# A fifth place for expert weights, with three experts asked for in routing and two when the first rows are gathered

### What does this kernel compute?

```python
D_MODEL, SEQ = 1024, 1024
N_EXPERTS, TOP_K, D_EXPERT = 64, 2, 256

def hierarchical_moe(h, w_router_group, w_router_expert, w_gate, w_up, w_down):
    ...
    expert_id = (g_idx[:, None] * EXPERTS_PER_GROUP + top_i).reshape(-1).astype(jnp.int32)
    order = jnp.argsort(expert_id)
    tok = order // TOP_K
    xs = ht[tok]
    group_sizes = jnp.zeros((N_EXPERTS,), jnp.int32).at[expert_id].add(1)
    gate = lax.ragged_dot(xs, w_gate, group_sizes)
    up = lax.ragged_dot(xs, w_up, group_sizes)
    y = lax.ragged_dot((jax.nn.silu(gate) * up).astype(xs.dtype), w_down, group_sizes)
    y = y * weights[order].astype(y.dtype)[:, None]
    out = jnp.zeros_like(ht).at[tok].add(y)
    return out.reshape(b, s, d)
```

### Which lines change?

The weights have five places in place of four. Four of them are there during routing, as before, and three are filled then. The fifth is allocated in `run_experts`, after the scratch memory of routing is released. Experts four and five (numbers 3 and 4) are asked for there, when the index columns of the first two gathers have been copied.

```diff
-SLOTS = 4
+SLOTS = 5
+EARLY = 3
...
         for p in places:
-            self.gate.append(p[:, 0:KT * D_EXPERT].rearrange("p (k n) -> p k n", k=KT))
...
+            self.add_place(p)
...
+
+    def add_place(self, p):
+        self.gate.append(p[:, 0:KT * D_EXPERT].rearrange("p (k n) -> p k n", k=KT))
+        self.up.append(p[:, KT * D_EXPERT:2 * KT * D_EXPERT].rearrange("p (k n) -> p k n", k=KT))
+        self.down.append(p[:, 2 * KT * D_EXPERT:2 * KT * D_EXPERT + 2 * D].rearrange("p (k n) -> p k n", k=2))
...
             sp.wait_ge(order_ready, 1)
-            for i in range(SLOTS):
+            for i in range(EARLY):
                 expert = experts.number(sp, slice(i, i + 1))
...
     with ExitStack() as mem:
+        experts.add_place(c.sb(mem, f"expert_{SLOTS - 1}", [P, 3 * KT * D_EXPERT])[:, :])
...
             def gate_up(i):
                 s, n = i % SLOTS, i // SLOTS
-                sp.wait_ge(first_used[s], n)
+                if n:
+                    sp.wait_ge(first_used[s], n)
...
             def down(i):
                 s, n = i % SLOTS, i // SLOTS
-                sp.wait_ge(down_used[s], n)
+                if n:
+                    sp.wait_ge(down_used[s], n)
...
             released = [[i + SLOTS for i in unit if i + SLOTS < UNITS[LAST][0]] for unit in UNITS]
+            sp.wait_ge(idx_ready, 2)
+            for i in range(EARLY, SLOTS):
+                gate_up(i)
+                down(i)
             for i in released[0]:
                 gate_up(i)
...
-                places += [c.sb(ex, f"expert_{i}", [P, wide])[:, :] for i in range(1, SLOTS)]
+                places += [c.sb(ex, f"expert_{i}", [P, wide])[:, :] for i in range(1, SLOTS - 1)]
```

More of the change, by code:

```diff
@@ L2362, in __init__ @@
         for p in places:
-            self.gate.append(p[:, 0:KT * D_EXPERT].rearrange("p (k n) -> p k n", k=KT))
-            self.up.append(p[:, KT * D_EXPERT:2 * KT * D_EXPERT].rearrange("p (k n) -> p k n", k=KT))
-            self.down.append(p[:, 2 * KT * D_EXPERT:2 * KT * D_EXPERT + 2 * D].rearrange("p (k n) -> p k n", k=2))
+            self.add_place(p)
         self.xg = c.sb(mem, "ex_x", [P, 2, D])
         self.table = c.sb(mem, "ex_table", [1, COUNT_AT + 1], I32)
+    def add_place(self, p):
+        self.gate.append(p[:, 0:KT * D_EXPERT].rearrange("p (k n) -> p k n", k=KT))
+        self.up.append(p[:, KT * D_EXPERT:2 * KT * D_EXPERT].rearrange("p (k n) -> p k n", k=KT))
+        self.down.append(p[:, 2 * KT * D_EXPERT:2 * KT * D_EXPERT + 2 * D].rearrange("p (k n) -> p k n", k=2))
     def number(self, eng, at):
@@ L2678, in run_experts @@
         TAIL = halves(LAST)
-        VISITS = N_EXPERTS // SLOTS
         @block.sync
```

### Where does the old version spend its time?

The page is one execution under the profiler, slowest core; times in us unless marked ns, Lnnn a source line. Parts: engine busy times, 40 slices in busy tenths (PEclk is TensorE's granted clock), DMA queues, the critical chain, the costliest instruction groups (busy, mean ns, idle before and its releaser), DMA issues. The chain is left out here.

```text
span 3346.1 us, 42393 instructions
## 1 busy us (share of the span) xinstructions
PE 2961.7 (89%) x17384; PEld 2237.1 (67%) x17384; DVE 1329.3 (40%) x2355; ACT 586.2 (18%) x1388; POOL 345.7 (10%) x511
## 2 busy tenths in 40 slices
PE   5988788999999999999999899898996948888883
PEld 4855566567777788888888788777875825455541
DVE  4645555822224442434343563553534431111114
ACT  2213214810000210100000341332011101111111
POOL 1011131000000100000000100442002101111112
PEclk8989899999999999999999899999998969999997
DMA  3100012011112111111111431001111148999995
GB/s 122 51 13 1 1 38 82 29 55 41 45 51 95 38 51 51 38 55 46 51 51 51 97 44 26 2 2 39 51 29 64 75 183 359 413 404 407 404 380 233
DMA packets 127057, 356.81 MB, mean 107 GB/s; under 512 B 14089, under 2 KB 58377, under 8 KB 109457
## 3 DMA queue, kind: packets, MB, share of 16 engines
q1 hardware_dynamic: 114320, 335.96, 27.8%
q0 software_dynamic: 10512, 16.80, 1.3%
q10 hardware_dynamic: 2032, 1.35, 0.1%
HBM read 343.18 MB, written 31.46 MB: 112 GB/s over the span
## 5 line engine op out<-in xcount | busy, mean ns | idle before, releaser
L427 PE MATMUL banks<-hT_upper,split_weights 128*128 128x512 f32 x2304 | 746.7, 401 | 14.8 <-PEq L193 8.3
L427 PEld LDWEIGHTS banks<-hT_upper,split_weights 128*128 128x128 f32 x2304 | 436.3, 189 | 117.5 <-issue 22.0
L418 PE MATMUL banks<-split_weights,hT_upper 128*128 128x512 f32 x1536 | 485.2, 397 | 22.6 <-DVE hT_lower L136 9.1
L427 PE MATMUL banks<-hT_lower,split_weights 128*128 128x512 f32 x1152 | 451.6, 392 | 0.0
L418 PEld LDWEIGHTS banks<-split_weights,hT_upper 128*128 128x128 f32 x1536 | 292.4, 192 | 86.1 <-issue 18.8
L418 PE MATMUL banks<-split_weights,uT_upper 128*128 128x512 f32 x1024 | 315.6, 389 | 0.0
L418 PE MATMUL banks<-split_weights,hT_lower 128*128 128x512 f32 x768 | 304.0, 396 | 0.0
L2769 PE MATMUL banks<-expert,ex_xT 128*64 128x256 f32 (+1 forms) x1536 | 253.2, 403 | 41.7 <-DMA expert<-in_w_up 22.7
L427 PEld LDWEIGHTS banks<-hT_lower,split_weights 128*128 128x128 f32 x1152 | 218.2, 189 | 55.1 <-issue 11.2
L2769 PEld LDWEIGHTS banks<-expert,ex_xT 128*64 128x64 f32 (+1 forms) x1536 | 160.5, 149 | 90.9 <-issue 55.1
L418 PEld LDWEIGHTS banks<-split_weights,uT_upper 128*128 128x128 f32 x1024 | 191.9, 188 | 39.7
(11 more groups left out here) (455 smaller groups left out, 3825.5 us busy)
## 6 DMA issues: line engine op xcount, KB each, us to landing
expert<-in_w_gate SPq DMA_DIRECT2D x48, 1024.0 KB, 11.5
expert<-in_w_up SPq DMA_DIRECT2D x48, 1024.0 KB, 18.2
expert<-in_w_down SPq DMA_DIRECT2D x48, 1024.0 KB, 20.9
raw_weights<-in_w_in SPq DMA_DIRECT2D x38, 1024.0 KB, 5.3
raw_weights<-in_w_up SPq DMA_DIRECT2D x16, 1024.0 KB, 5.3
raw_weights<-in_w_down SPq DMA_DIRECT2D x16, 1024.0 KB, 5.0
hT<-in_w_gate SPq DMA_DIRECT2D x16, 1024.0 KB, 10.1
hT<-in_w_up SPq DMA_DIRECT2D x16, 1024.0 KB, 16.7
```

Source lines behind the costliest of these rows:

```text
L418: last = pe.matmul(bank, acts[x][:, r * KT // 2 + k, m * P:(m + 1) * P].bitcast(F32R), w[y][:, k, :].bitcast(F32R), start=(r == 0 and k == ...
L427: last = pe.matmul(out, w[x][:, k, c0:c0 + P].bitcast(F32R), acts[y][:, k, t0:t0 + nt].bitcast(F32R), start=(k == 0 and x == y), stop=(k = ...
```

### How fast was the old version?

| what | before |
|---|---|
| time, median of 3 runs | 3342.12 us (3340.7 to 3346.53) |
| profiled execution, its own time | 3347.92 us |
| its span in the profile | 3346.1 us |
| granted TensorE clock, mean | 0.945 |
| TensorE (PE) busy | 2961.7 us, 89% |
| VectorE (DVE) busy | 1329.3 us, 40% |
| moved by the DMA engines | 356.81 MB |
| transfers of expert weights | 192 of 1 MB, the first asked for at 2722.70 us |
| PE idle for rows or weights in the expert phase | 12.2 us for rows, 48.3 us for weights |

### Did it help?

The kernel needs nearly the same time, 0.19% less.

The changed kernel takes 3339.24 us, median of 22 runs; the kernel before takes 3345.81 us, median of 22 runs beside it (its first three runs alone had a median of 3342.12). The ratio is 0.9981, with a 95% interval of 0.9975 to 0.9987: 6.4 us faster (4.3 to 8.4). The forecast gain was 14 us. Each kernel had one run far off (8041 and 10036 us), which the ratio leaves out.

A forecast was written before the change was run, and what follows sets the result against it. The prediction took the expert phase to be bound by its weight transfers, except for a hole at the start. Hole -12, handover +1, later gaps -3, the rest only shifted: 14 us off 3342.1, so 3328 us, 8 in 10 between 3319 and 3337.

The forecast's parts named there:

- third term: Later in the expert phase: the fifth place should also close some of the small later gaps, -3 us.
- last one: End of the phase: PE's last units and the combining of rows are only shifted, no time gained or lost.
- the phase is bound by its transfers: Middle of the expert phase: DMA share 1.01 at 406 GB/s, so what delays a transfer delays the end; PE idles inside.
- the hole closes: Start of the expert phase: five experts plus two gathers keep the engines busy until about 2765, -12 us.
- the handover: Near 2747, where experts four and five are asked for behind the first three: a little is lost, +1 us.
- milder rival: Gathers still land late, PE runs no earlier and its own units eat part of the gain: about 3336 us; no chance given.
- The rival named for the other side: Over the 500 us phase, more requests in flight lower 406 GB/s by 4%, costing 20 us: 3348 us; slower given 0.04.

### Why was the prediction half right?

**The main cause of the measured outcome.** The change closes a hole in the stream of expert weights at the start of the phase. In the 42 us from 20 to 62 us after the first request, the DMA engines lacked 12.5 us of work before and 2.2 us after. The weights of expert 61, the last that TensorE waits for, then land 9.2 us sooner (529.0 us after the first request against 538.2). TensorE's last two units give 2.8 us of that back at a lower clock, so the phase is 6.5 us shorter; the timed runs say 6.4 us (4.3 to 8.4). The prediction had a gain of 14 us, and 3328 us with a range of 3319 to 3337; the kernel takes 3339.24. Of these 11 us, 3.7 are the base: the prediction subtracts from 3342.12 us, the median of three runs, and the median of 22 is 3345.81. The other 7.5 are the gain, which was forecast more than twice too large: its third term, later gaps, brought nothing, and its last one, TensorE's last units, which was put at nothing, cost 2.8 us. The measured gain is 0.19% (0.13 to 0.25%), at the edge of the 0.2% that the prediction gave a chance of 0.87 to exceed.

**Right: that the phase is bound by its transfers, and that the hole counts.** Up to the landing of the weights of expert 61, four kernels need nearly the same time once the hole is taken off: 538.2 - 12.5 = 525.7 us before, 534.0 - 8.0 = 526.0 with four places and three experts asked for early, 532.4 - 4.7 = 527.7 with five places and four early, 529.0 - 2.2 = 526.8 with the change. The time of landing follows the hole within 2 us, whether TensorE starts at 27 us or at 31. Each half of the change alone is worth about half of it by its profile: the phase is 3.8 us shorter with the later request alone, 3.1 us with the fifth place alone. Their timed ratios, 0.9994 and 0.9993, have intervals that reach past 1.

**Nearly right: the hole closes, 12 us, less 1 us at the handover.** The first rows reached TensorE 4.2 us sooner and the first place was asked for again 3.9 us sooner, where the prediction had 4.9 and about 5.4. Its milder rival, in which the gathers still land late and TensorE runs no earlier, isn't seen: the wait for rows fell from 12.2 to 8.0 us. But the net was 10.3 us. The handover behind three experts costs 0.4 us (a share of 0.93 over 6 us); the rest is a second, small gap that the prediction didn't have, between the reloading of the first place and the release of the next two: 0.82 and 0.90 of 6 us each, in the changed kernel:

```profile
2739.30:2745.30 6.00, 0.00 (x0) 0.00 (x0) 0.06 (x1) 0.00 (x0) 2.67 (x4) 0.50 0.93 363
...
2763.30:2769.30 6.00, 6.00 (x44) 3.33 (x41) 0.00 (x0) 0.38 (x1) 0.00 (x0) 1.00 0.82 335
2769.30:2775.30 6.00, 5.02 (x33) 3.19 (x33) 1.80 (x3) 1.47 (x3) 1.31 (x3) 1.00 0.90 366
```

**Wrong: "the fifth place should also close some of the small later gaps (-3 us)".** It brought nothing beyond its part in closing the hole; the time up to the landing of expert 61's weights without the hole is 526.8 us against 525.7. The DMA share is a mean over 16 engines, and late in the phase a mean below 1 isn't time in which transfers stand still. In the changed kernel the gate and up weights of expert 61 were asked for at 3225.97 and 3226.42, and the view of transfers issued then says:

```profile
issues: line engine op xcount, KB each, median us to landing
expert<-in_w_gate SPq DMA_DIRECT2D x1, 1024.0 KB, 7.2
expert<-in_w_up SPq DMA_DIRECT2D x1, 1024.0 KB, 21.9
```

Both count on one semaphore, so 7.2 us is when half of its 32 marks were in, and 21.9 us when all were: 3248.3. The windows in between:

```profile
3231.00:3234.00 3.00, 3.00 (x31) 2.39 (x28) 0.11 (x1) 0.00 (x0) 2.03 (x4) 1.00 1.00 406
3234.00:3237.00 3.00, 3.00 (x28) 1.78 (x26) 0.00 (x0) 0.38 (x1) 0.00 (x0) 1.00 0.78 294
3237.00:3240.00 3.00, 3.00 (x24) 1.43 (x22) 0.00 (x0) 0.00 (x0) 0.00 (x0) 1.00 0.32 128
3240.00:3243.00 3.00, 2.83 (x18) 1.21 (x14) 0.82 (x2) 0.73 (x2) 0.00 (x0) 1.00 0.26 109
```

The share falls to 0.26 while weights that TensorE needs next, asked for 14 us earlier, still haven't landed: most engines have done their part, and a few are behind. The trace's record of the semaphore has 24 of the 32 marks 10.0 us after the up weights were asked for, 28 after 15.5 and the last after 21.9. The Trainium skill, page "DMA: Bandwidth & Descriptors", section "Why a DMA increments its semaphore by 16 and not by 1", says that one transfer is spread over up to 16 engines that finish independently, and that each adds its one when its own data has landed; the trace agrees, with 11.9 us between the 24th mark and the 32nd. More places let the faster engines run further ahead, and the last mark comes no sooner for it. The records of single packets point the same way. From 3 us after the first request to the landing of expert 61's weights, fewer than two packets are in flight for 9.5 us in the kernel before, 5.0 us with four places and three experts asked for early, 2.9 us with five places and four early, and at no time in the changed kernel. Without that time the landings lie at 528.7, 529.0, 529.5 and 529.0 us. So the 9.2 us that the landing gained match the 9.5 us in which next to nothing was in flight, and the change has taken all of that time. That the slowest engines never stood idle in it, so that filling later dips of the mean brings nothing, is still inferred, since the records don't name the engine.

**Wrong: "the rest, PE's last units and the combining of rows, is only shifted".** The combining was (50.8 us against 50.9). The last units weren't: from the landing of expert 61's weights to TensorE's end it is 37.1 us, not 34.3. With five places and nothing filled or left out, every profile (three of three) has two more stretches at half the clock (1.2 GHz) in the last two units, where the granted clock is 0.72 and 0.66 over 6 and 5 us and was 1.00 before, and their down passes take 5.2 us each, not 3.5. With small matmuls put into TensorE's short waits there, both stretches went, the passes took 3.5 and 3.65 us, and the phase 564.0 us instead of 566.1, though the filling overran the waits. So it is shown that the two stretches go when TensorE isn't idle there, and that they cost the 3 us; it isn't shown that these waits are enough to bring them. The same four waits (1.42, 0.47, 1.22 and 0.78 us) cost nothing before the change, and with only the wait for expert 61's weights filled one of the two stretches went while the short waits stayed. What decides it stays open. The Trainium skill, page "TensorE: Matmul & The Clock Gate", section "HAM oscillation — how this bites in real kernels", describes a kernel in which waits of about 3 to 5 us for a DMA put the next group of matmuls on the slow clock. The trace agrees on the long wait for expert 61's weights (5.58 us, and the gate pass behind it took 5.2 us, against 3.6 with the wait filled); the waits ahead of the two later stretches are shorter than those of the page. How far the loss is in the timed runs isn't shown either: their intervals are wider than 3 us.

**A bound that the prediction missed.** The sum of all transfers doesn't end the phase. Without the 6 MB of the last two experts' weights the time was that of the change (0.9982 of the kernel before against 0.9981), where 15 us of transfers less would have taken off 10 to 15 us, had their sum set the end. The last transfer that counts is that of expert 61's gate and up weights; the rest of one unit and two whole units of TensorE's work, 34 to 37 us, lie behind it.

**The sum again**, predicted and measured in us: the hole -12 and the handover +1, measured -10.3 together; later gaps -3, measured +1.1 (526.8 - 525.7, within the 2 us by which this difference varies); the last units 0, measured +2.8. That makes -14 against -6.4, and -6.5 by the marks before rounding. The rival named for the other side, a rate that falls with more requests in flight, isn't seen: 408 GB/s against 406 in the middle of the phase.

### What carries over to other kernels?

A hole in a saturated stream of transfers is worth what the stream's last awaited landing gains, so follow the gain to that landing and then to the end; what lies behind it can take part of it back. Don't book a mean DMA share below 1 as time to be won while anything is still in flight: look at when the last marks of the transfers come in, for a few engines may be the whole bound. Where the work behind the last landing is short groups of matmuls with waits of a microsecond between them, cost it at both levels of the clock.

### What did the runs show of the hardware that wasn't expected?

- The marks of one pair of 1 MB transfers spread more and more in a long stream. In the changed kernel's record of the semaphores the 24th and the 32nd mark of a place's gate and up weights are 0.3 us apart for expert 0, 1.5 us for expert 5, 7.0 us for expert 30 and 11.9 us for expert 61. With four places they are 7.5 us apart at expert 61.
- Two stretches at half the clock in the last two units cost 3.3 us (5.2 - 3.5 and 5.27 - 3.65). They came at the same instructions in both profiles of the changed kernel and in that with four of its five experts asked for early, so they aren't chance from run to run; yet with the last pair's weights left out they were gone, with the same waits in TensorE within 0.3 us.
